# Two transformer blocks on one core: the norm's first diagonal placed among the additions, its consumers started by feature half, and a position table loaded in four separate parts

### Which function is being tuned?

```python
def rms_norm(x, gain):
    xf = x.astype(jnp.float32)
    y = xf * lax.rsqrt(jnp.mean(xf * xf, axis=-1, keepdims=True) + EPS)
    return (y * gain.astype(jnp.float32)).astype(x.dtype)

# second block, for each of 2 layers
h = rms_norm(x, norm_mix[l])
x = x + hybrid_mixer(h, ...)
h2 = rms_norm(x, norm_mlp[l])
x = x + jnp.square(jax.nn.relu(h2 @ w_up[l])) @ w_down[l]

# first block: dense MLP, embedding, and the band attention's bias
h = h + (jax.nn.silu(xn @ w_gate) * (xn @ w_up)) @ w_down
h = h + (p_i @ w_ple_up) * jax.nn.sigmoid(rmsnorm(h, g) @ w_ple_gate)
rel = np.clip(qi - kj + LEFT_CHUNKS * CHUNK, -(CHUNK - 1), REL_CLIP) + (CHUNK - 1)
bias = rel_table[:, rel].astype(jnp.float32)      # in_rel_bias
```

### What was edited?

`vector_norm` is cut in two: `vector_factors` computes reciprocal and diagonal of one tile. `vector_add_acc` calls it for tile 0 between the additions of bank 2 and bank 3, at five norms: the one ahead of the dense MLP, the embedding norm behind it, the norms ahead of both MLPs of the second block, and the norm ahead of its second mixer. The first product of an MLP waits for three of the four halves and asks for the fourth ahead of its fifth contraction step (`k == 4`) in the first output group. `tensor_wide_first` waits for each half where it first needs it. The four loads of the table are issued one by one with four slabs behind each.

```diff
+def vector_factors(dve, L, m, t, keep=False):
+    rstd = vector_rstd(dve, L, m, t)
+    out, x = (m.xn[:, t, :], m.h[:, t, :]) if keep else (m.diag[:, t, :], m.ident)
+    dve.tensor_scalar(out, x, rstd, None, ALU.mult).then_inc(m.xn_ready, L.up(m.xn_ready))
+
+def vector_norm(dve, L, m, outs, keep=False, lows=(None, None), begun=0):
-    for t in range(TT):
-        rstd = vector_rstd(dve, L, m, t)
-        ...
+    for t in range(begun, TT):
+        vector_factors(dve, L, m, t, keep)

-def vector_add_acc(dve, L, m):
+def vector_add_acc(dve, L, m, factors=False):
     for b in range(4):
+        if b == 3 and factors:
+            vector_factors(dve, L, m, 0)
         dve.wait_ge(m.acc_full, L.next(m.acc_full))

 # tensor_tall, opening=True for the first product of an MLP
     for f in range(2):
         for k in range(KD):
+            if opening and f == 0 and k == 4:
+                pe.wait_ge(m.parted, L.next(m.parted))

 # tensor_mlp
-    pe.wait_ge(m.parted, L.next(m.parted, 4))
+    pe.wait_ge(m.parted, L.next(m.parted, 3))

 # tensor_wide_first
     for t in range(TT):
-        pe.wait_ge(m.parted, L.next(m.parted, 2))
         pe.wait_ge(ring.drained, L.room(ring))
         bank = L.bank(ring)
         for k in range(KD):
+            if k % 4 == 0:
+                pe.wait_ge(m.parted, L.next(m.parted))

 # build, on the queue of the loads
-            sync_bias(sp, m)
-            sync_stream(sp, m, dense, m.before_experts)
+            for chunk in range(4):
+                sync_bias(sp, m, chunk)
+                sync_stream(sp, m, dense + 4 * chunk, dense + 4 * chunk + 4)
+            sync_stream(sp, m, dense + 16, m.before_experts)
```

More of the change, by code:

```diff
@@ L627, in vector_rstd @@
     return m.small[:, 48 + t:49 + t]
-def vector_norm(dve, L, m, outs, keep=False, lows=(None, None)):
-    for t in range(TT):
-        rstd = vector_rstd(dve, L, m, t)
-        out, x = (m.xn[:, t, :], m.h[:, t, :]) if keep else (m.diag[:, t, :], m.ident)
-        dve.tensor_scalar(out, x, rstd, None, ALU.mult).then_inc(m.xn_ready, L.up(m.xn_ready))
+def vector_factors(dve, L, m, t, keep=False):
[5 more added lines that the diff above has]
+        vector_factors(dve, L, m, t, keep)
     at = lambda t, half: (slice(None), slice(4 * half, 4 * half + 4), slice(t * P, (t + 1) * P))
@@ L734, in parts, with tensor_tall @@
     return as_rounded(m, high), as_rounded(m, x)
-def tensor_tall(pe, L, m, name, x, ring):
+def tensor_tall(pe, L, m, name, x, ring, opening=False):
     w = L.slab(name)
@@ L1152, in vector_retention @@
     vector_lows(dve, L, m)
-    vector_add_acc(dve, L, m)
+    vector_add_acc(dve, L, m, True)
 def tensor_mlp(pe, L, m, name, steps, gated):
-    pe.wait_ge(m.parted, L.next(m.parted, 4))
+    pe.wait_ge(m.parted, L.next(m.parted, 3))
     pe.wait_ge(m.acc_drained, L.sums_taken())
@@ L1163, in tensor_mlp @@
         if s < steps:
-            tensor_tall(pe, L, m, f"{name}.up0", parts(m, m.xT, m.xT_high), m.a)
+            tensor_tall(pe, L, m, f"{name}.up0", parts(m, m.xT, m.xT_high), m.a, s == 0)
             if gated:
@@ L1189, in scalar_mlp, with vector_mlp @@
         L.up(m.v.full, steps)
-def vector_mlp(dve, L, m, steps, gated):
+def vector_mlp(dve, L, m, steps, gated, factors):
     for s in range(steps):
@@ L1215, in vector_mlp @@
         vector_lows(dve, L, m)
-    vector_add_acc(dve, L, m)
+    vector_add_acc(dve, L, m, factors)
 def tensor_embedding(pe, L, m, i):
@@ L1559, in vector_band, with sync_bias @@
     vector_add_acc(dve, L, m)
-def sync_bias(sp, m):
+def sync_bias(sp, m, chunk):
     sp.wait_ge(m.bias_clear, 1)
     table = m.w["rel_bias"]
[L1567 to L1575, removed]
+    t, low = chunk // 2, 64 * (chunk % 2)
+    keys = 64 * (chunk + 1)
+    width = P * (t + 1)
+    first = (64 * chunk) - (keys - 1) + 63
+    at = TILE_KEYS[t].start + width - keys
+    source = bass.AP(tensor=table.tensor, offset=table.offset + first,
+                     ap=[[1, 64], [REL, HEADS_A], [1, keys]])
+    sp.dma_start(m.bias[low:low + 64, :, at:at + keys], source).then_inc(m.bias_in, 16)
 STEPS_MOE = FF_MOE // STEP_MOE
@@ L2938, in _ @@
             vector_retention(dve, L, m)
-            vector_norm(dve, L, m, [(G_FFN, m.xT, m.xT_high)], lows=(None, 1))
-            vector_mlp(dve, L, m, FF_DENSE // STEP_FF, True)
-            vector_norm(dve, L, m, [(G_PLE, m.xT, m.xT_high)], lows=(1, None))
+            vector_norm(dve, L, m, [(G_FFN, m.xT, m.xT_high)], lows=(None, 1), begun=1)
+            vector_mlp(dve, L, m, FF_DENSE // STEP_FF, True, True)
+            vector_norm(dve, L, m, [(G_PLE, m.xT, m.xT_high)], lows=(1, None), begun=1)
             vector_ple(dve, L, m)
@@ L2950, in _ @@
             for layer in range(LAYERS2):
-                vector_norm(dve, L, m, [(G_MIX2 + 8 * layer, m.xT, m.xT_high)], lows=(layer, None))
+                vector_norm(dve, L, m, [(G_MIX2 + 8 * layer, m.xT, m.xT_high)], lows=(layer, None), begun=int(layer > 0))
                 vector_mixer(dve, L, m, layer)
-                vector_norm(dve, L, m, [(G_MLP2 + 8 * layer, m.xT, m.xT_high)], lows=(None, 1))
-                vector_mlp(dve, L, m, FF2 // STEP_FF, False)
+                vector_norm(dve, L, m, [(G_MLP2 + 8 * layer, m.xT, m.xT_high)], lows=(None, 1), begun=1)
+                vector_mlp(dve, L, m, FF2 // STEP_FF, False, layer + 1 < LAYERS2)
             dve.wait_ge(m.acc_drained, L.at(m.acc_drained))
```

### What does the profiler show before the change?

One profiled execution on the slowest core, in us unless ns is written; L12 is line 12 of the kernel. 1 busy time (PEld: TensorE's weight loads), 2 busy tenths in 40 slices (PEclk: granted clock), 3 DMA queues, 4 the chain that ended last, 5 costly groups with the idle time before them and its releaser, 6 DMA issues.

```text
span 2655.4 us, 32717 instructions
## 1 busy us (share of the span) xinstructions
PE 2524.3 (95%) x13527; PEld 2137.8 (81%) x13527; DVE 1889.1 (71%) x1979; ACT 1460.8 (55%) x1361; POOL 0.2 (0%) x4
## 2 busy tenths in 40 slices
PE   7998999987999999999999999899889999998999
PEld 6977997866888888888888887787669988876898
DVE  5656456547889898888888897668665565866654
ACT  4343335544767676767667675545653345555432
POOL 0000000000000000000000000000000000000000
PEclk9999999998999999999999999899999999998999
DMA  7544854328999999999999994344135545522553
GB/s 242 190 136 141 228 190 158 127 97 288 368 342 363 342 365 336 367 338 358 343 351 354 351 354 151 120 147 158 64 127 175 190 143 171 163 78 97 171 190 127
DMA packets 301812, 597.59 MB, mean 225 GB/s; under 512 B 13552, under 2 KB 105952, under 8 KB 301664
## 3 DMA queue, kind: packets, MB, share of 16 engines
q1 hardware_dynamic: 301664, 595.50, 64.9%
HBM read 594.41 MB, written 1.05 MB: 224 GB/s over the span
## 4 chain that ended last, share of the span: by engine, by line
PE 84%; DVE 10%; ACT 4%; issue 1%; DMA 1%; SPq 0%; DVEq 0%; ACTq 0%
PE ps L213 82%; DVE ring_rounded L714 3%; ACT high_rounded L701 1%; DVE arena_rounded L2099 1%; PE ps L1817 1%; DMA ring<-in_w_down_dense 1%; DVE arena L2615 0%; DVE xT_rounded L650 0%; ACT arena L1354 0%; DVE h L899 0%; PE ps L1334 0%; DMA ring<-in_w_in_a 0%; DVE arena L2745 0%; DVE xT L644 0%; DVE arena L2598 0%
## 5 line engine op out<-in xcount | busy, mean ns | idle before, releaser
L213 PE MATMUL ps<-high_rounded,arena_rounded 128*128 128x512 f32 x2768 | 868.8, 395 | 14.8 <-DVE arena_rounded L724 8.1
L714 DVE TENSOR_TENSOR ring_rounded<-ring,high_rounded 128x2048 fp32r<-128x2048 f32 (+3 forms) x231 | 512.9, 2230 | 264.3 <-ACT high_rounded L701 263.2
L701 ACT ACTIVATE high_rounded<-ring 128x2048 fp32r<-128x2048 f32 (+3 forms) x231 | 430.4, 1864 | 365.1 <-PE ps L213 336.4
L213 PEld LDWEIGHTS ps<-high_rounded,arena_rounded 128*128 128x128 f32 x2768 | 517.6, 190 | 127.0 <-DVE arena_rounded L724 9.3
L213 PE MATMUL ps<-ring_rounded,arena_rounded 128*128 128x512 f32 x1000 | 394.2, 394 | 0.0
L213 PE MATMUL ps<-xT_high_rounded,high_rounded 128*128 128x256 f32 x1280 | 364.0, 284 | 14.3 <-DVE xT_rounded L650 7.5
L213 PE MATMUL ps<-xT_rounded,high_rounded 128*128 128x256 f32 x1280 | 361.7, 283 | 0.0
L213 PE MATMUL ps<-xT_high_rounded,ring_rounded 128*128 128x256 f32 x1280 | 361.7, 283 | 0.0
L213 PE MATMUL ps<-arena_rounded 128*128 128x512 f32 x928 | 357.0, 395 | 2.5 <-DVE arena_rounded L2118 2.3
L2099 DVE TENSOR_TENSOR arena_rounded<-arena,high_rounded 128x2048 fp32r<-128x2048 f32 x136 | 309.1, 2287 | 31.8 <-ACT high_rounded L1881 31.8
L1881 ACT ACTIVATE high_rounded<-arena 128x2048 fp32r<-128x2048 f32 x136 | 258.9, 1916 | 65.7 <-PE ps L213 65.6
(11 more groups left out here) (283 smaller groups left out, 2912.4 us busy)
## 6 DMA issues: line engine op xcount, KB each, us to landing
arena<-in_w_down_moe SPq DMA_DIRECT2D x88, 1024.0 KB, 5.2
arena<-in_w_up_moe SPq DMA_DIRECT2D x72, 1024.0 KB, 5.6
ring<-in_w_gate_moe SPq DMA_DIRECT2D x56, 1024.0 KB, 5.3
arena<-in_w_gate_moe SPq DMA_DIRECT2D x56, 1024.0 KB, 5.5
ring<-in_w_in SPq DMA_DIRECT2D x50, 1024.0 KB, 5.1
ring<-in_w_up_moe SPq DMA_DIRECT2D x40, 1024.0 KB, 5.3
ring<-in_w_up SPq DMA_DIRECT2D x32, 1024.0 KB, 5.4
ring<-in_w_down SPq DMA_DIRECT2D x32, 1024.0 KB, 4.9
```

The lines of the kernel that those rows point to most:

```text
L213: return self.pe.matmul(out, lhsT, rhs, start=start, stop=stop, skip_group_check=True)
L701: act.activation(as_rounded(m, m.highs[n % HIGHS][:, 0:size]), m.slots[n % RING][:, 0:size], ACT.Copy).then_inc(m.rounded, 1)
L714: dve.tensor_tensor(as_rounded(m, slot), slot, as_rounded(m, m.highs[n % HIGHS][:, 0:size]), ALU.subtract).then_inc(m.slabs_split, 1)
```

### What were the times without the change?

| what | before |
|---|---|
| measured, median of 3 | 2654.04 us |
| the profiled execution's own time | 2657.15 us |
| its span in the trace | 2655.4 us |
| TensorE busy | 2524.3 us (95%) |
| VectorE busy | 1889.1 us (71%) |
| ScalarE busy | 1460.8 us (55%) |
| share of the chain that ended last: TensorE, VectorE, ScalarE | 84%, 10%, 4% |
| granted TensorE clock, mean | 0.976 |
| 256-column products behind the last MLP norm, start to start | 0.11 us |
| table parts, 256, 512, 768, 1024 KB: issue to landing | 8.5, 10.6, 13.0, 14.5 us |

### What happened to the run time?

Change in run time: -0.15%.

| what | before | after |
|---|---|---|
| measured, median of 17 runs each | 2651.71 us (2648.16 to 2657.31) | 2648.12 us (2643.89 to 2652.23) |
| ratio after / before, 95% interval | | 0.9985 (0.9978 to 0.9991), that is -4.0 us (-5.8 to -2.4) |
| profiled execution: own time, span | 2657.15, 2655.4 us | 2651.11, 2649.3 us |

The account below looks back on a forecast made before the run. TensorE, busy 95% of the span, was taken to bound the kernel. Early start -1.95 and -0.15, early diagonal +1.7 and table -0.8 summed to -1.2 us, so 2652.8 us, range 2649.6 to 2656.0 us.

Parts of the forecast that it names:

- Three norms open an MLP: -1.95 us: At the three norms ahead of an MLP, TensorE begins one subtraction, about 0.65 us, earlier; -1.95 us in all.
- Nothing elsewhere but 0.15 us: Where a mixer or the embedding gate follows, TensorE is held by slabs or barely waits; -0.15 us allowed.
- The early diagonal costs time: Moved between the additions, it delays tile 1's chain: about +0.43 us at three MLP norms and the second layer's mixer norm, +1.7 us.
- The table ... -0.8 us: With four slabs between the table's parts, TensorE's 0.77 us stall for a late slab should vanish: -0.8 us.
- The sum, "-1.2 us, so 2652.8 us": Whole kernel: -1.95 - 0.15 + 1.7 - 0.8 = -1.2 us, so 2652.8 us; chance within 0.2% 0.90.
- The way to slower, four stalls for four parts: Each table part delays a slab, four TensorE stalls of 2 us or more; about 2663 us; chance slower by over 0.2% 0.04.

### Why was the prediction wrong?

The main cause of the measured gain, as far as the traces show one, is fixed waits that the change takes away: the stall behind the position table (-1.0 us) and the early start of the first products behind three norms (-0.6 us each), less what the early diagonal costs (+0.3 us at each of four norms: the three and the second mixer's). That makes -1.7 us of the -4.0 us measured at first (-5.8 to -2.4). The same kernel measured twice more gave -1.1 and -3.6 us; the three together, weighted by their intervals, give -3.1 us (-4.3 to -1.9), so that the fixed waits are somewhat over half of it. The rest stands at no fixed place of the traces. In the timed runs it goes with TensorE's mean granted clock, -1.27 us for each 0.001. Whether the change raises that clock by itself is not settled.

**"Three norms open an MLP: -1.95 us" by the early start. Right in mechanism, nearly right in size.** With the early start alone the last MLP norm took 8.18 us against 8.78 us, -0.60 us at each of three, -1.8 us. The forecast took half of the 1.29 us of two subtractions, 0.65 us, and one was worth 0.60 us: consecutive VectorE instructions overlap a little in these rows.

**Nothing elsewhere but 0.15 us. Right at the mixers, open at one gate.** With the early start alone, the norm ahead of the second mixer gained 0.14 us and lost it again within 12 us. At the embedding gate behind the dense MLP up to 0.4 us went, at a place where the clock differs between the traces; with the table alone as much went there. What the early start gives there is not settled.

**The early diagonal costs time: "+1.7 us". Right in sign, too large.** It stands between the third and the fourth addition, on the chain of tile 1. Tile 0's products did start earlier by it, but VectorE turned them into features no earlier, as it waits for tile 1's factor before it touches them. Alone it made the kernel slower at the edge of the interval, 2655.46 against 2653.92 us (ratio 1.0009, 1.0000 to 1.0017), and the whole change without it took 2645.67 us, against 2648.17 us with it. But each norm lost 0.28 us, not 0.43 us, so the term is +1.1 us. The forecast added up whole durations (0.16 + 0.28 us). VectorE overlaps neighbours: the last addition began 0.20 us behind the start of the diagonal (2459.16 against 2458.96 us), not 0.29 us, and the reciprocal began at 2458.77 us, 0.08 us before the third addition's 0.69 us were over.

**"The table ... -0.8 us". Right in mechanism, too small.** The stall is gone, ScalarE's wait of 10.9 us for a slab with it, and it was worth 1.02 us. The 0.77 us of idle time is what the modelled ends of the matmuls leave; the distance of the starts gives the cost.

**The sum, "-1.2 us, so 2652.8 us". This is the step that failed, in three parts.** The measured 2648.12 us lie 4.7 us below it. The largest part is the level from which it was counted. 2654.04 us was the median of three runs; over 17 runs the kernel before took 2651.71 us, 2.3 us less, and later 2653.92 us (35 runs) and 2651.41 us (19 runs). Single runs of one kernel lie 8 to 10 us apart. The second part is the size of the terms: as measured they sum to -1.8 - 1.0 + 1.1 = -1.7 us, 0.5 us more gain, most of it from the diagonal, charged 1.7 us where it cost 1.1 us. The third is the 1.9 us by which the two medians lie further apart (3.6 us) than the fixed places explain; the sum had no term for it, and its cause is open. The lower bound of 2649.6 us lay 3.2 us below the forecast. The true level with the fixed places alone (2650.0 us), or the assumed level with the measured difference (2650.4 us), would have stayed above it; both together did not.

**The way to slower, four stalls for four parts.** It did not come. With only the table issued in parts ScalarE waits for no slab of the dense MLP any more, and TensorE's stall there went with -1.02 us.

**What stays open.** Measured differences were mostly larger than the fixed places, in the direction of each edit: -3.2 against -1.8 us for the early start, +2.4 against +1.1 us for the diagonal, -5.7 against -2.8 us for the change without the diagonal. At equal mean clock they come to -1.3, +2.6 and -3.5 us, and all but the diagonal's lie within their errors of the places. The two kernels with the shortest norms also have the highest mean clock, 0.9792 and 0.9793 against 0.9774 and 0.9773. Over the 119 later runs, those with the early start have 0.9786 (43 runs) and those without 0.9776 (76 runs). This may be the shorter idle time at the norms, or chance: single runs spread over 0.975 to 0.982, the whole change at its second measurement had 0.9775, and the table alone, with norms as before, 0.9786. No run here set the one apart from the other. The Trainium skill says in "TensorE: Matmul & The Clock Gate", Part 1: The HAM clock gate, that the number of slow matmuls of one and the same kernel differs from run to run. The traces agree: two traces of the changed kernel differ in just this behind the norm ahead of the dense MLP, with 1.00 granted in the one from 229.5 to 232 us and 0.89 in the other from 228.5 to 232 us.

### What carries over to other kernels?

Work moved ahead on an in-order engine is paid by whatever stood there: before moving an instruction into a gap, look at whether the gap exists (here the last two additions ran back to back) and which of the two tiles ends the chain. Start a consumer by the piece where its first piece of work covers the wait for the next; that was the sure gain. Issue a bulk load in parts between the slabs of the stream whose queue it shares, and when a change is worth less than 0.1%, count its waits from paired traces, measure the kernel before in many runs beside it, and give its level the width that they show. The paired traces did not tell all of the measured time here: they gave 1.7 us of some 3.1 us.

### What did the runs show of the hardware?

**Four loads of the table in a row held up the queue behind them.** Issued together they took 7.96 us of the issuing queue, and the 1 MB slabs behind them 2.81, 1.71, 3.27 and 1.89 us to issue; with four slabs between the parts each part took 0.60 to 0.74 us and each slab 0.37 us.

**TensorE has two paces at one granted clock.** This is the window from 80 to 110 us of the kernel before, in the retention's long run of products, at granted clock 1.00 (columns as above):

```profile
80.00:110.00 30.00, 30.00 (x257) 30.00 (x256) 23.88 (x27) 9.66 (x6) 0.00 (x0) 1.00 0.60 195
```

And with the early start alone, which does the same work there:

```profile
80.00:110.00 30.00, 30.00 (x267) 30.00 (x266) 24.54 (x27) 9.61 (x5) 0.00 (x0) 1.00 0.61 204
```

The median distance of the starts of 256-column products is 0.118 us in the first and 0.113 us in the second, and it holds through this whole window. Of eight traces, all with the same instructions here, five show the slower pace and three the faster: the early start alone, the diagonal alone, and the whole change at its third measurement but not at its first and second. So it belongs to the execution and not to the edit. From 30 to 210 us it makes 1.7 us, as much as the whole change. The Trainium skill gives in "TensorE: Matmul & The Clock Gate", section "Wait — 56ns, not 53.3ns?", the columns over 2.4 GHz and 2.5 ns more for each product; an estimate by it for 256 columns is 109 ns. Neither pace here is that fast, and the measurement decides.

**The half clock costs by place.** Of two half-clock stretches one cost time and one did not. At 229.5 to 232 us, where TensorE has work throughout, 14 products began instead of 24, and the paired traces differ by 1.6 us there. Another, in the band attention at about 550 us, cost 1.6 us in the trace of after and was given back in full within 10 us, in a wait that became shorter by as much (steps of +1.60 and -1.62 us in the paired starts).
